# Two expert tables streamed through SBUF once, with a dense table of shares, in place of gathered expert rows

## The chip, the cores and the metric

The kernel runs on one core of one Trainium2 chip. The metric is device time in microseconds (us) of one execution; lower is better. The text names the engines as the profile does: PE is TensorE (PEld its weight loads), DVE VectorE, ACT ScalarE, POOL GpSimd, SP the engine that issues most DMAs.

## What is computed

Two model blocks run one after the other on 256 tokens of width 1024, all in f32. The first block has attention with 16 meta tokens and a state-space model (SSM) side by side, an output projection, and then the feed-forward that the change touches: for each token, 8 heads choose 16 experts each out of 128 x 128, by product keys. Cut to what matters:

```python
def peer_ffn(h, w_query, sub_keys, peer_u, peer_v):
    q = (hc @ w_query).astype(jnp.float32).reshape(PEER_CHUNK, PEER_HEADS, PEER_DK)
    s1 = jnp.einsum('chd,hkd->chk', q[..., :PEER_HALF], keys1)
    s2 = jnp.einsum('chd,hkd->chk', q[..., PEER_HALF:], keys2)
    v1, i1 = lax.top_k(s1, PEER_TOPK)
    v2, i2 = lax.top_k(s2, PEER_TOPK)
    cand = v1[..., :, None] + v2[..., None, :]
    sc, ci = lax.top_k(cand, PEER_TOPK)
    idx = i1[ci // 16] * PEER_N_KEYS + i2[ci % 16]
    g = jax.nn.softmax(sc, axis=-1)
    act = jax.nn.gelu(jnp.einsum('chkd,cd->chk', peer_u[idx], hc)) * g
    return jnp.einsum('chk,chkd->cd', act, peer_v[idx])
```

`peer_u` and `peer_v` have 16384 rows of 1024 f32 each, 67.1 MB a table; every token uses 128 rows of each. The second block has an even layer (dilated and differential attention) and an odd layer (block-sparse attention), each with its input projections of 512 columns and an output projection.

## The kernel before

The 256 tokens are two tiles of 128. All engines run hand-ordered programs: Python generators yield after each piece, and helpers such as `steps`, `beside` and `paced` (L221 to L260) interleave them, which fixes the order in each engine's queue. A queue is worked off in order; a waiting instruction holds all behind it.

Weights come in chunks of 512 columns through a ring of three buffers (`Weights`, L87; `pump`, L120): SP issues a load when the chunk three places earlier has been used.

The first block does tile 0 up to `close_mixer` (L1058) and `query` (L1136), which projects the queries in TensorE and leaves the scores of 16 key sets in `t.S`. `Peer` (L1247) is the feed-forward. `choose` picks the top 16 of each head on VectorE (`top16`, L1305); then for each of 16 heads x 16 places, 256 in all, GpSimd's `gathers` (L1491) fetch for every token its row of a joined table `peer_uv`, u and v side by side, 1 MB in all, into a slot of `expert_rows`. `vector` (L1418) takes the dot product of the u half with the token (L1426), `scalar` (L1452) makes gelu times the share of it and a diagonal matrix, and `tensor` (L1475) adds the v half into PSUM with that diagonal as the stationary operand (L1486), four products of 64 rows each.

Everything else that can run beside the gathers does: attention, SSM and closing of tile 1 (`rest`, L2743), and from step 140 on the whole second block of tile 0 (`ahead`, L2760, drawn 2.35 pieces per gather by `AHEAD`). When the last gathered row has been added, tile 1's second block runs alone (`main`, L2801). In the second block `project` (L1793) issues the projections (L1825), `stream` the attention; tile 0's `Lane` has a spare PSUM bank for `project`, tile 1's takes over tile 0's banks once that has finished, and its `turn_half` and `first_half` do half of the output projection early.

## Time and profile before

| | us |
|---|---|
| median of 3 runs (1170.03 to 1173.71) | 1171.27 |
| the profiled execution: span from first to last instruction | 1174.8 |
| PE busy in it | 955.4 |
| DVE busy in it | 733.2 |
| ACT busy in it | 535.4 |
| POOL busy in it | 297.2 |

The page gives for the profiled execution its span alone, so that is its own time here; the median of the runs lies 3.5 us lower. Busy time is what the instructions of an engine cover; a busy PE is not PE at its peak, since matmuls are pipelined. A granted clock of 1.00 is TensorE's upper level, 2.4 GHz; 0.50 would be the lower, 1.2 GHz; values between are mixtures over a stretch.

### The profile page before, as it was taken

The page shows a single profiled execution, that of the slowest core. Times are in us where ns is not written, and L with a number is a line of the kernel's source. Part 1 is how long each engine was busy: PE and PEld are TensorE (multiplying, and loading weights), DVE is VectorE, ACT ScalarE, POOL GpSimd, SP SyncE. Part 2 cuts the span into 40 slices and gives each one's busy share as a digit, 9 for nine tenths or more (in the row PEclk, how much of TensorE's full clock was granted, in tenths as well). Part 3 has the DMA queues.
Part 4 walks back from the last instruction along what each step waited for, and adds up shares of the span by engine and source line. Part 5 has one row for each costly group of instructions (what it writes and reads, how often), then busy time and mean ns, then how long its engine had stood idle before and what let it go on. Part 6 is the DMA issues. An engine that isn't in the chain of part 4 may idle for free.

```text
span 1174.8 us, 14173 instructions
## 1 busy us (share of the span) xinstructions
PE 955.4 (81%) x4746; PEld 422.0 (36%) x4746; DVE 733.2 (62%) x2006; ACT 535.4 (46%) x1409; POOL 297.2 (25%) x298
## 2 busy tenths in 40 slices
PE   4998987866767578775798977898877799999998
PEld 4765532212222222221133332223333234554564
DVE  5876665689998575557745656656667742342353
ACT  5332259733424534434564654464674732322231
POOL 0000222353444343333332223333223610000000
PEclk9898997787877888887798988999897799999998
DMA  8044898899999999999999997999998987637630
GB/s 316 12 177 153 351 391 306 324 399 388 407 380 370 426 421 425 423 422 421 415 418 425 426 424 295 424 423 419 425 424 334 421 318 299 223 144 298 233 144 19
DMA packets 51881, 395.36 MB, mean 337 GB/s; under 512 B 5808, under 2 KB 10544, under 8 KB 11616
## 3 DMA queue, kind: packets, MB, share of 16 engines
q0 software_dynamic: 37536, 270.91, 56.8%
q1 hardware_dynamic: 13696, 122.83, 26.1%
q8 instruction: 38, 0.62, 0.2%
q10 hardware_dynamic: 576, 0.72, 0.2%
q14 instruction: 35, 0.29, 0.1%
HBM read 393.38 MB, written 1.05 MB: 336 GB/s over the span
## 4 chain that ended last, share of the span: by engine, by line
PE 47%; DVE 20%; DMA 16%; ACT 12%; issue 4%; POOL 1%; SPq 0%; DVEq 0%; ACTq 0%
PE bank L1825 16%; DMA expert_rows<-in_peer_uv,peer_idx 15%; PE bank L1486 9%; DVE expert_rows L1426 7%; PE bank L1155 4%; ACT L1555 3%; PE bank L2098 2%; ACT L1464 2%; PE bank L2057 2%; DMA x_res<-in_x 2%; PE bank L708 1%; DVE r L970 1%; PE bank L1696 1%; PE bank L1732 1%; PE bank L412 1%
## 5 line engine op out<-in xcount | busy, mean ns | idle before, releaser
L1486 PE MATMUL bank<-expert_rows,peer_diag 64*64 64x512 f32 x2048 | 328.5, 731 | 132.1 <-ACT peer_diag L1471 126.3
L1501 POOL DMA_INDIRECT expert_rows<-in_peer_uv,peer_idx x256 | 284.0, 1109 | 553.7 <-PE bank L1486 504.2
L1426 DVE CUSTOM_DVE_ANT_0 expert_rows<-expert_rows,HN 128x1024 f32<-128x1024 f32 x256 | 309.4, 1221 | 103.9 <-DMA expert_rows<-in_peer_uv,peer_idx 100.9
L1825 PE MATMUL bank<-w_ring,b_xt 128*128 128x512 f32 (+1 forms) x576 | 278.4, 610 | 3.4 <-DVE b_xt L1626 3.4
L1464 ACT ACTIVATE peer_dots<-peer_dots 128x1 f32<-128x1 f32 x256 | 51.5, 201 | 329.9 <-DVE peer_dots L1426 328.7
L1486 PEld LDWEIGHTS bank<-expert_rows,peer_diag 64*64 64x64 f32 x2048 | 63.2, 150 | 311.1 <-ACT peer_diag L1471 235.3
L1825 PEld LDWEIGHTS bank<-w_ring,b_xt 128*128 128x128 f32 x576 | 101.7, 195 | 137.9 <-issue 131.2
L1471 ACT ACTIVATE peer_diag<-peer_eyes,peer_dots 128x64 f32<-128x64 f32 x256 | 89.0, 348 | 8.8 <-PE bank L1486 0.5
L1555 ACT ACT_TABLE_LOAD x58 | 74.4, 1283 | 20.9 <-DMA cols<-in_cols 5.5
L1465 ACT ACTIVATE peer_dots<-peer_dots,peer_ex 128x1 f32<-128x1 f32 x256 | 75.4, 295 | 8.3
L1464 ACT ACT_TABLE_LOAD x51 | 65.4, 1283 | 1.9 <-DVE peer_dots L1426 0.9
L1155 PE MATMUL bank<-w_ring,xt 128*128 128x512 f32 (+1 forms) x160 | 61.5, 531 | 0.0
L1909 DVE TENSOR_REDUCE b_hs<-b_sq 128x8 f32<-128x512 f32 (+1 forms) x16 | 10.4, 653 | 69.7 <-ACT b_sq L1856 69.7
L2182 ACT ACTIVATE b_s<-b_s,b_mn 128x128 f32<-128x128 f32 (+3 forms) x96 | 39.1, 419 | 26.8 <-DVE b_mn L2123 26.6
L2123 DVE CUSTOM_DVE_ANT_0 b_s<-bank,alibi 128x128 f32<-128x128 f32 (+1 forms) x80 | 24.4, 353 | 29.5 <-PE bank L2057 25.6
L1155 PEld LDWEIGHTS bank<-w_ring,xt 128*128 128x128 f32 x160 | 29.9, 196 | 35.1 <-issue 33.7
L2604 POOL DMA_DIRECT2D out<-x_res x4 | 2.3, 564 | 136.4 <-DVE x_res L1752 110.8
L2073 PE MATMUL bank<-ident,b_s 128*128 128x128 f32 (+2 forms) x124 | 22.0, 301 | 11.9 <-DVE b_pT L2138 11.2
L2138 DVE COPY b_pT<-bank 128x512 f32<-128x512 f32 (+2 forms) x28 | 17.6, 630 | 20.3 <-PE bank L2073 13.0
L1850 ACT ACTIVATE b_raw<-bank,b_ss 128x512 f32<-128x512 f32 (+1 forms) x16 | 10.5, 654 | 38.2 <-PE bank L1825 38.2
L2073 PEld LDWEIGHTS bank<-ident,b_s 128*128 128x128 f32 (+2 forms) x124 | 16.2, 152 | 32.0 <-issue 14.7
L1022 POOL COPY last<-r 128x2 f32<-128x2 f32 x16 | 3.0, 187 | 88.9 <-DVE r L970 88.9
(408 smaller groups left out, 1159.2 us busy)
## 6 DMA issues: line engine op xcount, KB each, us to landing
w_ring<-in_w_in_e SPq DMA_DIRECT2D x16, 2048.0 KB
w_ring<-in_w_in_o SPq DMA_DIRECT2D x14, 2048.0 KB
w_ring<-in_w_query SPq DMA_DIRECT2D x8, 2048.0 KB
w_ring<-in_w_out SPq DMA_DIRECT2D x4, 2048.0 KB
w_ring<-in_w_out_e SPq DMA_DIRECT2D x4, 2048.0 KB
w_ring<-in_w_out_o SPq DMA_DIRECT2D x4, 2048.0 KB
w_ring<-in_w_in SPq DMA_DIRECT2D x2, 2048.0 KB
expert_rows<-in_peer_uv,peer_idx POOLq DMA_INDIRECT x256, 16.7
```

What stands on the lines that cost most here:

```text
L1155: ins = t.pe.matmul(t.PS[4 + u % 2][:, 0:n * P], t.xt[:, k, :], t.w.at(f + i, k, c * P, (c + n) * P), start=k == 0, stop=k == KT - 1)
L1426: t.dve.tensor_tensor_reduce(u, u, t.HN[:, it // PH, :], 1.0, 0.0, ALU.mult, ALU.add, self.dots[:, it, k:k + 1]).then_inc(*self.dotted.add())
L1464: t.ach.step(t.act.activation(one, one, ACT.Gelu))
L1465: t.act.activation(one, one, ACT.Copy, scale=share).then_inc(*self.weighed.add())
L1471: t.act.activation(self.diag[:, d % self.RD, :], self.eyes[:, :], ACT.Copy, scale=one).then_inc(*self.diagd.add())
L1486: ins = t.pe.matmul(t.PS[2 * T + r][HALF * c:HALF * (c + 1), :], self.diag[tokens, d % self.RD, :], self.slot(n)[tokens, D + c * 512:D + ( ...
L1501: t.pool.indirect_dma_start(self.slot(n), None, t.dram["peer_uv"], bass.IndirectOffsetOnAxis(ap=self.idx[:, it, k:k + 1], axis=0)).then_in ...
L1555: t.act.preload_act_table_set("natural_log_exp_and_others")
L1825: ins = t.pe.matmul(pa[:, 0:n], L.xt[:, k, :], t.w.at(i, k, 0, n), start=k == 0, stop=k == KT - 1)
L2073: ins = t.pe.transpose(L.pt[0:x.m, n * P:(n + 1) * P], L.s[:, nb[id(x)] % R, n * P:n * P + x.m], t.ident[:, :])
L2123: ins = t.dve.tensor_tensor_reduce(scores(x, j), bank[id(x)][:, j * x.w:(j + 1) * x.w], bias, 1.0, 3e38, ALU.add, ALU.min, L.mn[:, column( ...
L2182: ins = t.act.activation(p, p, ACT.Exp, bias=L.mn[:, column(x, j)], scale=-1.0, **kw)
```

## The change

Gathers, dot products, diagonals and their PSUM sums go. In their place, after both tiles have been closed, `Experts` does the feed-forward for all 256 tokens at once:

- `activations` (L1361 of the new kernel): the u table passes through the weight ring in 32 chunks of 4 expert tiles, laid out so that each chunk is 128 x 4096 f32. For every tile of 128 experts 8 products of 256 columns (the tokens) give the dot product of each expert with each token; ScalarE's gelu writes them into a table `G` of 128 tiles x 256 tokens. Query 1 is woven between the first pairs, and VectorE chooses experts meanwhile.
- `share` and `turn`: the softmax of a tile's 8 heads at once, then the two key numbers and the share of each (head, place) are transposed.
- `weights` (L1397): for each token, VectorE builds a one-hot tile of the first key number times the share, GpSimd one of the second, and a product of the two on TensorE sums them into a 128 x 128 table of shares. Four tokens share a bank; VectorE multiplies it into `G`.
- `values` (L1452): the v table passes through the ring; 512 products of 512 columns sum `G` times v into four banks, which are added to the tokens.

Tile 0's second block then runs to its end (`LAG` is larger than its number of pieces), then tile 1's. `close_mixer` scales the tokens by their norm in the product that turns them. Tile 0's lane has no spare bank and no lead. Attention 1 runs beside query 0; mixing and SSM of tile 1 follow alone. Cut to its core:

```diff
-EVEN_PACE, ODD_PACE, AHEAD = (1.0, 0.8), (0.7, 0.45), 2.35
+EVEN_PACE, ODD_PACE, LAG = (1.0, 0.8), (0.7, 0.45), 100000
...
+PEER_TILES, TILES_A_CHUNK = 128, 4
+QUERY_BEHIND = (1, 3, 5, 7)
...
+LOADS += [("glu_w", 0, 512), ("w_out", 0, 512), ("w_out", 512, 512)]
+for _c in range(NCHUNK):
+    LOADS += [("peer_u", _c, CHUNK)]
+    if _c in QUERY_BEHIND:
+        LOADS += [("w_query", QUERY_BEHIND.index(_c) * CHUNK, CHUNK)]
+LOADS += [("peer_v", c, CHUNK) for c in range(NCHUNK)]
...
         for h in range(2):
-            t.pe.wait_ge(*added.at(h + 1))
             for k in range(4):
-                ins = t.pe.transpose(t.PS[6 + h][:, k * P:(k + 1) * P],
-                                     t.X[:, T, (4 * h + k) * P:(4 * h + k + 1) * P], t.ident[:, :])
+                ins = t.pe.matmul(t.PS[6 + h][:, k * P:(k + 1) * P], t.X[:, T, (4 * h + k) * P:(4 * h + k + 1) * P],
+                                  t.rdiag[:, :], start=True, stop=True)
...
-        t.act.activation(t.rstd[:, 5 + T:6 + T], t.root[:, 5:6], ACT.Exp, scale=-0.5).then_inc(*rooted.add())
-        t.rstd_ready[T] = rooted.at(5)
+        t.ach.step(t.act.activation(t.rstd[:, 5:6], t.root[:, 5:6], ACT.Exp, scale=-0.5))
+        t.act.activation(t.rdiag[:, :], t.ident[:, :], ACT.Copy, scale=t.rstd[:, 5:6]).then_inc(*rooted.add())
...
-class Peer:
+class Experts:
...
+    def activations(self, banks):
...
+        def pe():
+            t.pe.wait_ge(*t.x_turned[1])
+            for c in range(NCHUNK):
+                t.w.wait(t.pe, of[c])
+                for n in range(c * pairs, (c + 1) * pairs):
+                    if n >= 2:
+                        t.pe.wait_ge(*self.kept.at(n - 1))
+                    for x in range(2):
+                        m = (2 * (n % pairs) + x) * P
+                        for k in range(KT):
+                            ins = t.pe.matmul(banks[n % 2][:, x * SEQ:(x + 1) * SEQ], t.w.at(of[c], k, m, m + P),
+                                              t.hT[:, k, :], start=k == 0, stop=k == KT - 1)
...
+        def act():
...
+                if 2 * n in self.overlaid:
+                    t.act.wait_ge(*self.overlaid[2 * n])
+                t.act.wait_ge(*self.seen.at(n + 1))
+                gelus(t)
+                t.act.activation(t.G[:, 2 * n:2 * n + 2, :].rearrange("p i t -> p (i t)"), banks[n % 2][:, :],
+                                 ACT.Gelu).then_inc(*self.kept.add())
...
+    def weights(self, banks):
...
+        def pool():
...
+                for x in range(Q):
+                    ins = t.pool.tensor_scalar(t.hot[:, n % 2, 1, x, :], iota, self.turned[:, 1, n * Q + x:n * Q + x + 1],
+                                               None, ALU.is_equal)
...
+        def dve():
...
+                    if n >= 2:
+                        t.dve.wait_ge(*self.spread.at(n - 1))
+                    for x in range(Q):
+                        m = n * Q + x
+                        ins = t.dve.tensor_scalar(t.hot[:, n % 2, 0, x, :], iota, self.turned[:, 0, m:m + 1],
+                                                  self.turned[:, 2, m:m + 1], ALU.is_equal, ALU.mult)
+                    ins.then_inc(*self.first.add())
+                if n:
+                    t.dve.wait_ge(*self.spread.at(n))
+                    g = t.G[:, :, at(n - 1)]
+                    t.dve.tensor_tensor(g, banks[(n - 1) % 2][:, :].rearrange("p (t i) -> p i t", t=Q), g,
+                                        ALU.mult).then_inc(*self.weighed.add())
...
+        def pe():
...
+                for x in range(Q):
+                    ins = t.pe.matmul(banks[n % 2][:, x * NKEY:(x + 1) * NKEY], t.hot[:, n % 2, 0, x, :],
+                                      t.hot[:, n % 2, 1, x, :], start=True, stop=True)
...
+    def values(self, banks):
...
+                for h in range(2):
+                    ins = t.pe.matmul(banks[2 * T + h][:, :], t.G[:, i, T * P:(T + 1) * P],
+                                      t.w.at(of[c], 2 * x + h, 0, 512), start=i == 0, stop=i == PEER_TILES - 1)
...
-        self.each, self.lag, self.lead = 512 // w, 2, (3, 0)[T]
+        self.each, self.lag, self.lead = 512 // w, 2, 0
...
+    run(side_by_side(query(t, 0), attention1(t, 1)))
     t.w.pump(t.sp)
...
+    run(mix_attention(t, 1))
+    for _ in ssm(t, 1):
+        t.w.pump(t.sp)
+    run(close_mixer(t, 1))
...
+    for n, _ in enumerate(peer.activations((t.PS[0], t.PS[1]))):
+        t.w.pump(t.sp)
+        if n > 2:
+            next(asked, None)
+        next(chosen, None)
...
+    run(peer.weights((t.PS[2], t.PS[3])))
...
+    for _ in itertools.islice(one, LAG):
+        pass
+    run(side_by_side(one, two))
```

The order of instructions moves most in TensorE's queue. Before, from the start of tile 0's second block on (L1603), four products per gathered row (L1486) alternate with that block's projections (L1825):

```order
L1486 MATMUL bank<-expert_rows,peer_diag 64x512 x72
L1603 MATMUL bank<-ident,x_res 128x128 x8
L1486 MATMUL bank<-expert_rows,peer_diag 64x512 x8
L1825 MATMUL bank<-w_ring,b_xt_1418 128x512
L1486 MATMUL bank<-expert_rows,peer_diag 64x512 x4
L1825 MATMUL bank<-w_ring,b_xt_1418 128x512 x2
```

Now the same engine has, from the last woven query product on, the u table (L1377), the turning of the lists (L1348), the shares (L1445), the v table (L1465), and only then tile 0's second block (L1574, L1796):

```order
L1377 MATMUL bank<-hT,w_ring 128x256 x720
L1348 MATMUL bank<-ident,peer_e 128x128 x2
L1348 MATMUL bank<-ident,peer_sc 128x128
...
L1445 MATMUL bank<-hot 128x128 x256
L1465 MATMUL bank<-w_ring,G 128x512 x512
L1574 MATMUL bank<-ident,x_res 128x128 x8
L1796 MATMUL bank<-w_ring,b_xt_5433 128x512 x24
```

What ran beside the gathers now stands behind 1792 products of the feed-forward in the same queue. VectorE's queue in the stage of the shares, from the end of tile 1's choice on (`hot` holds the one-hot tiles, `peer_turned` the transposed lists, `G` the activations):

```order
L1298 TENSOR_REDUCE peer_e<-peer_pairs 128x2x16
L1319 COPY peer_top<-peer_sc 128x8
L1320 TENSOR_TENSOR peer_sc<-peer_sc,peer_top 128x128
L1324 TENSOR_REDUCE peer_sums<-peer_sc 128x8
L1325 RECIPROCAL peer_inv<-peer_sums 128x8
L1326 TENSOR_TENSOR peer_sc<-peer_sc,peer_inv 128x128
L1355 COPY peer_turned<-bank 128x3x128 x2
L1428 TENSOR_SCALAR hot<-rows,peer_turned 128x128 x8
L1434 TENSOR_TENSOR G<-bank,G 128x128x4
L1428 TENSOR_SCALAR hot<-rows,peer_turned 128x128 x4
```

The last two rows repeat for all 64 groups. The choice, which stood between the dot products of gathered rows before, now stands in one piece ahead of this.

## Rows read from the trace of the kernel before

**Rows 1.** The page's first sections: span, busy time of each engine, the gathers' DMA queue.

```profile
span 1174.8 us, 14173 instructions
...
PE 955.4 (81%) x4746; PEld 422.0 (36%) x4746; DVE 733.2 (62%) x2006; ACT 535.4 (46%) x1409; POOL 297.2 (25%) x298
...
q0 software_dynamic: 37536, 270.91, 56.8%
```

**Rows 2.** Three stretches; us, busy PE, PEld, DVE, ACT, POOL (instructions), clock, DMA share, GB/s.

```profile
252.00:961.00 709.00, 551.00 (x2850) 196.97 (x2846) 483.77 (x1277) 352.42 (x963) 241.64 (x219) 0.86 0.99 406
964.30:1172.30 208.00, 197.24 (x804) 108.04 (x804) 77.13 (x226) 59.94 (x169) 5.17 (x10) 0.98 0.51 196
990.00:1140.00 150.00, 143.39 (x625) 79.57 (x624) 57.82 (x167) 45.54 (x124) 1.41 (x3) 1.00 0.57 218
```

**Rows 3.** TensorE by line and shape; xcount of records | busy us, mean ns | idle before, releaser.

```profile
L1155 PE MATMUL bank<-w_ring,xt 128*128 128x512 f32 x96 | 44.4, 611 | 0.0
...
L1155 PE MATMUL bank<-w_ring,xt 128*128 128x256 f32 x64 | 17.3, 410 | 0.0
...
L1178 PE MATMUL bank<-keys,qT 128*128 128x128 f32 x64 | 10.2, 299 | 3.0 <-ACT qT L1208 2.5 <-issue 0.5
...
L359 PE MATMUL bank<-x_t,w_ring 128*128 128x128 f32 x64 | 7.4, 277 | 0.0
...
L1083 PE MATMUL bank<-ident,x_res 128*128 128x128 f32 x16 | 2.6, 283 | 0.4 <-DVE x_res L1117 0.4
```

**Rows 4.** The chain that ended last: start us, duration us, engine, tile, line, records.

```profile
50.13 7.34 PE bank L359 x64
...
116.21 3.71 PE bank L1155 x16
...
1061.50 19.15 PE bank L1825 x44
```

**Rows 5.** ScalarE's timeline in close_mixer of tile 0: start us, us, what.

```profile
115.50 1.06 ACT L1102 ACTIVATE HN<-x_res 128x1024 f32<-128x1024 f32 x1 [2.55 <-DVE x_res L1117]
...
117.01 0.20 ACT L1107 ACTIVATE rstd<-root 128x1 f32<-128x1 f32 x1
```

**Rows 6.** ScalarE by line and shape.

```profile
L1464 ACT ACT_TABLE_LOAD x51 | 65.4, 1283 | 1.9 <-DVE peer_dots L1426 0.9
...
L1200 ACT ACTIVATE qs<-bank,rstd 128x512 f32<-128x512 f32 x6 | 4.0, 668 | 0.0
...
L769 ACT ACTIVATE diagd<-ident,cols 128x128 f32<-128x128 f32 x4 | 1.3, 385 | 0.0
```

**Rows 7.** VectorE's timeline in the last steps of the SSM of tile 0.

```profile
96.09 0.45 DVE L961 TENSOR_TENSOR a<-bank,cos 128x288 f32<-128x288 f32 x1
...
98.87 0.80 DVE L970 TENSOR_TENSOR_SCAN r<-small,v 128x144 f32<-128x144 f32 x2
...
105.48 0.87 DVE L1009 TENSOR_SCALAR mT<-zs,cols 128x128 f32<-128x128 f32 x4
```

**Rows 8.** VectorE's instructions on the choice's scratch tile, whole span.

```profile
0.00:1174.80 1174.80, 111.34 (x393) 0.89 0.83 337
```

**Rows 9.** VectorE by line and shape.

```profile
L1752 DVE TENSOR_TENSOR x_res<-bank,x_res 128x512 f32<-128x512 f32 x4 | 2.8, 692 | 12.0 <-PE bank L1732 12.0
...
L1009 DVE TENSOR_SCALAR mT<-zs,cols 128x128 f32<-128x128 f32 x8 | 1.8, 304 | 0.1
L1930 DVE TENSOR_SCALAR b_sq<-b_sq 128x512 f32<-128x512 f32 x4 | 1.7, 426 | 7.6 <-ACT b_gate L1866 7.6
```

**Rows 10.** GpSimd by line and shape.

```profile
L1586 POOL COPY e_K<-o_KS 128x256 f32<-128x256 f32 x1 | 0.4, 400 | 0.1
...
L2521 POOL COPY o_kc<-phi_pe 128x32 f32<-128x32 f32 x1 | 0.2, 221 | 0.0
```

**Rows 11.** TensorE's costliest line from 964.3 to 1172.3 us.

```profile
L1825 PE MATMUL bank<-w_ring,b_xt 128*128 128x512 f32 (+1 forms) x256 | 117.2, 594 | 2.0 <-DVE b_xt L1626 2.0
```

**Rows 12.** The page's costliest group of instructions.

```profile
L1486 PE MATMUL bank<-expert_rows,peer_diag 64*64 64x512 f32 x2048 | 328.5, 731 | 132.1 <-ACT peer_diag L1471 126.3
```

More of the change, by code:

```diff
@@ L705, in pe @@
             t.pe.wait_ge(*placed.at(1))
[L706 removed]
+            t.w.wait(t.pe, f[c])
             for k in range(4):
[L708 removed]
+                ins = t.pe.matmul(banks[c][:, :], turned_to[:, k, :], t.w.at(f[c], k, 0, 512), start=k == 0,
                                   stop=k == 3)
@@ L1183, in pe @@
         yield from project(0)
-        yield from score(0)
-        yield from project(1)
-        for u in range(1, NQ):
+        for u in range(NQ):
             if u + 1 < NQ:
@@ L1223, in act @@
         yield from wait_for(0)
-        copy(0)
-        place(0)
-        yield
-        keep(0)
-        yield
-        yield from wait_for(1)
-        for u in range(1, NQ):
+        for u in range(NQ):
             copy(u)
@@ new lines, in __init__ @@
+        self.sc, self.e = room.sb("peer_sc", [P, NI, TOPK]), room.sb("peer_e", [P, 2, NI, TOPK])
+        self.pairs = room.sb("peer_pairs", [P, 2, TOPK, TOPK])
+        self.turned = room.sb("peer_turned", [P, 3, SEQ])
+        self.chosen, self.shared, self.expd, self.laid, self.placed = (
+            t.sem(f"peer_{x}") for x in ("chosen", "shared", "expd", "laid", "placed"))
+        self.seen, self.kept, self.first, self.second, self.spread, self.weighed = (
+            t.sem(f"peer_{x}") for x in ("seen", "kept", "first", "second", "spread", "weighed"))
@@ new lines, in turn, with dve @@
+    def turn(self, T, bank):
+        t = self.t
+        heads = slice(T * PH, (T + 1) * PH)
+        lists = (self.e[:, 0, heads, :], self.e[:, 1, heads, :], self.sc[:, heads, :])
+        def pe():
+            t.pe.wait_ge(*self.chosen.at((T + 1) * PH))
+            t.pe.wait_ge(*self.shared.at(2 * T + 2))
+            for n, a in enumerate(lists):
+                ins = t.pe.transpose(bank[:, n * P:(n + 1) * P], a.rearrange("p h k -> p (h k)"), t.ident[:, :])
+            ins.then_inc(*self.laid.add())
+            yield
+        def dve():
+            yield
+            t.dve.wait_ge(*self.laid.at(T + 1))
+            t.dve.tensor_copy(self.turned[:, :, T * P:(T + 1) * P],
+                              bank[:, 0:3 * P].rearrange("p (n m) -> p n m", n=3)).then_inc(*self.placed.add())
+            yield
+        return steps(pe(), dve())
@@ L1581, in join @@
     t, joined = L.t, L.sem("joined")
+    t.pool.wait_ge(*L.done["x"])
     for n, (of, to, ready) in enumerate(pairs):
+        while ready not in L.other.done:
+            yield
         t.pool.wait_ge(*L.other.done[ready])
@@ L2211, in woven @@
     for _, _, needs in stage:
-        while not all(x() if callable(x) else x in L.done for x in needs):
-            next(lane, None)
-            yield
         owed += rate
@@ L2219, in woven @@
         yield
+        while not all(x() if callable(x) else x in L.done for x in needs):
+            next(lane, None)
+            yield
     for _ in lane:
@@ L2732, in both_blocks @@
     t.w.pump(t.sp)
-    asked, started = query(t, 0), peer.begin()
-    for _ in range(7):
-        next(asked)
-    next(started)
-    for _ in range(7):
-        next(asked)
-    next(started)
-    t.w.pump(t.sp)
-    t.pool.wait_ge(*t.heads_ready[1])
-    peer.gathers(0, peer.FEW)
-    rest = paced((lambda: asked, 2.0), (lambda: attention1(t, 1), 1.0), (lambda: mix_attention(t, 1), 1.0), (lambda: ssm(t, 1), 1.1),
-                 (lambda: close_mixer(t, 1), 1.0), (lambda: query(t, 1), 0.7))
@@ new lines, in both_blocks @@
+    wanted = [("w_in_e", c, 512) for c in (0, 512, 1024)]
+    for n, _ in enumerate(peer.values([t.PS[4 + i] for i in range(4)])):
+        t.w.pump(t.sp)
+        if n == 48:
+            t.sp.wait_ge(*peer.summed.at(24))
+            for T in range(QT):
+                src = slice(0, 2 * P) if T else slice(P, 2 * P)
+                for a, m in ((t.bias[T][:, :, :], dram["alibi"][:, :, src]), (t.count[T][:, :], dram["count"][:, src]),
+                             (od.cbias[T][:, :, :], dram[f"cbias{T}"])):
+                    t.sp.dma_start(a, m).then_inc(t.bias_in, 16)
+                if T == 0:
+                    for a, m in ((od.pe_in[:, :, :], "phi_pe"), (od.w2[:, :, :], "phi_w2")):
+                        t.sp.dma_start(a, dram[m]).then_inc(t.bias_in, 16)
+        if wanted and t.w.open() and t.w.next == len(t.w.loads):
+            t.w.ahead(0, *wanted.pop(0))
@@ new lines, in both_blocks @@
+    while wanted and t.w.open():
+        t.w.ahead(0, *wanted.pop(0))
+    for L, at in zip(lanes, (2, 4)):
+        L.done["x"] = peer.total.at(at)
+    one = second_block(lanes[0], (lambda: lambdas(t, ev), lambda: even_layer(lanes[0], ev, EVEN_PACE[0]),
+                                  lambda: odd_layer(lanes[0], od, ODD_PACE[0])), out)
+    two = second_block(lanes[1], (lambda: even_layer(lanes[1], ev, EVEN_PACE[1]),
+                                  lambda: beside(odd_layer(lanes[1], od, ODD_PACE[1]),
+                                                 positions(t, od, peer.total.at(4), lanes[0]), 1.0)), out)
```

576 lines of the change are left out of this document (215 added, 361 removed).

## Prediction

> **What bounds the kernel now.** I read the page's first sections to see which resource is near its limit, then a table of stretches, then single durations. The page shows no engine at its limit over the whole span: TensorE 955.4 us of 1174.8, VectorE 733.2, and 270.91 MB gathered through the software queue [rows 1]. By stretch it is plainer. From 252 to 961 us the 16 DMA engines are 99% busy at 406 GB/s while TensorE is busy 551 of 709 us [rows 2]: there the gathers of expert rows end last, and tile 0's whole second block hides beside them. In the last 208 us TensorE is busy 197 us, at a granted clock of 0.98, and DMA half idle: tile 1's second block is bound by TensorE. So a change that trades gather traffic for products trades the resource that is short in the long stretch for the one that is short everywhere else.
>
> **What one f32 product costs.** This price carries the sum. The program issues 32 products at L359, 48 of 512 columns and 32 of 256 at L1155; the trace counts 64, 96 and 64 matmul records [rows 3]. Each such product leaves two records, and both must be paid. A transpose leaves one: 16 at L1083 in the program, 16 in the rows. Dense stretches then give: 16 records of 256 columns in 3.71 us, so 0.46 us a product, with one latency still in it; 44 records of 512 in 19.15 us, so 0.87 us a product; 64 of 128 columns in 7.34 us, 0.23 us [rows 4]. Half of the 512-column price is 0.435, so a 256-column product lies between 0.435 and 0.465; I take 0.45.
>
> **The sum, stage by stage**, on the clock of the profiled execution.
>
> (1) Up to tile 0's query nothing moves except in close_mixer: the turning of the tokens now waits for their norm. Now it runs right behind the last addition and the query starts at 116.2; the norm's square starts at 115.50 and its last step at 117.01 [rows 5]. Add a 0.39 us copy for rdiag [rows 6], eight products of 0.23 instead of transposes of 0.16, and the eviction: about +4.5, so 121. VectorE's scaled copy of the tokens goes, but nothing waited for it there.
>
> (2) Query 0 beside attention 1: 32 products at 0.87, 16 transposes at 0.16, 16 score products at 0.32 (10.2 us over 64 records [rows 3]), 36 us; attention adds eight products of 272 columns (near 0.48), 16 transposes, 16 products of 64 columns (0.23 at most) and a few for the meta tokens, 12 to 15 us. TensorE takes them in one queue; with the single query bank I take 52 us: 173.
>
> (3) The attention half of the output projection: eight products (7 us), one eviction before, one addition after, 10 us: 184 with the hand-overs.
>
> (4) SSM of tile 1, now alone instead of among gathers. One of its 16 steps on VectorE, where nothing else was mixed in, runs from 96.09 to 98.87, 2.78 us, and from the last scan at 98.87 to the end of the four scalings at 106.35 it is 7.5 us [rows 7]. 16 x 2.78 + 7.5 = 52: 236.
>
> (5) close_mixer for tile 1, from the same rows as (1): 7.4 us of products, the addition, the norm, turning and eviction, 14: 250.
>
> (6) The activations: 1024 products of 256 columns, 461 us. Query 1 is woven into the same queue, 36 us more, and 2 for the start: 749. Hidden here: ScalarE's 64 evictions at 0.67 [rows 6] against 7.2 us of products for each; the choice of experts, which costs VectorE 111 us in the rows on its scratch tile and at most some 160 in all [rows 8], against 499; and the DMA, 36 loads of 128 x 4096 f32, 2.1 MB, some 5.2 us each at the 406 GB/s of [rows 2] against 14.4 us of products per chunk. If the choice were late, ScalarE would wait at its pair 50 or 54, some 400 us into the stage; it is not near.
>
> (7) Behind the last activation: eviction 0.67, a table load 1.28 [rows 6], one Exp, a sum, a reciprocal and a product, six transposes, two copies: 6 us: 755.
>
> (8) The shares, 64 groups of four tokens, with TensorE nearly idle (four 128-column products, 0.9 us a group). VectorE has four TENSOR_SCALAR of 128 columns, 0.22 each when four follow one another (1.8 us over 8), and one 512-column product out of a bank, 0.69 [rows 9]: 1.6, with two waits 1.7. GpSimd builds the other four one-hot tiles; between 0.22 us for 32 columns and 0.40 for 256 [rows 10] one costs 0.30 or a little more, 1.2 a group. No row shows these two side by side. If they overlap fully a group takes 1.7 (109 us), if everything goes in turn 2.8 (179 us). I take 2.2, the middle: 141 us, 896. The rows show VectorE's TENSOR_SCALAR between SBUF tiles at 426 ns for 512 columns where the product of two inputs takes 692 [rows 9], so it runs at 1.6 times the rate. The Trainium skill (SBUF — State Buffer, section Who interferes with whom) says that such an instruction takes the port pair which GpSimd also needs and that the later of the two blocks until the other has ended; by that rule 109 us is out of reach, and the sum would have 134 to 179 us here. No row here tests it.
>
> (9) The values: 512 products of 512 columns at 0.87, 445 us, and 2 for a slow start: 1343. DMA again needs about a third of that.
>
> (10) Tile 0's second block. It hid beside gathers; now nothing else runs. In tile 1's stretch 128 products of its projections (256 records) take 117.2 us [rows 11], 0.92 each with what is woven between; all 160 make 147, and TensorE's other work there is 197 - 147 = 50. Tile 0 has the same 160 and fewer keys, so at most that: 193 if packed, with 46 for the rest. But tile 0 loses its spare bank, so after each of 16 jobs TensorE waits for the eviction (about 1.4, some of it covered), and it does not use the early half-projection: I add 37 us: 230, ending at 1573. Bounds 195 (packed) and 245.
>
> (11) Tile 1's second block has the same program and cover as now: from 964.3 to the span's end, 210.5 us [rows 2]. End: 1784.
>
> What the change removes is inside (6) to (10): 256 gathers with the 328.5 us of products that spread their rows [rows 12], and the dot products and evictions around them. None of it is subtracted twice: the stretch from 250 to 961 us, 711 us, becomes 1323. Against the profiled 1174.8 that is +609. The runs' median of 1171.3 lies 3.5 lower, so I predict 1780 us.
>
> **Rivals.**
> *The shares in turn (0.17).* GpSimd and VectorE build their one-hot tiles strictly one after the other and the product waits as well: 2.8 a group, +38, 1818 us. For it: the faster form above; the Trainium skill's rule on the shared port pair, named there, would do this. Against it: the eviction product reads a bank, and GpSimd can start the next group under it.
> *Tile 0 packs as well as tile 1 does (0.15).* 195 instead of 230: 1745 us. For it: tile 1's stretch has TensorE busy 197 of 208. Against it: that tile has the second bank and the early half.
> *The clock (0.08).* Over 900 us of products end to end the granted clock falls short. From 990 to 1140 it was 1.00 at 143 busy of 150 us [rows 2], which speaks against it; in stretches with pauses it was 0.86, which is what would follow if the products stall on something I overlook. At 0.94 on average (6) and (9) get 58 us longer: 1838.
> *The other side: faster (0.02).* Everything hangs on the price of a product. The stretch that replaces 711 us must shrink by 612. It would if the table products took one column per cycle in a single record, a quarter of the price: 906 us become 227 and the kernel ends near 1100. The point from which this decides is about 0.15 us for 256 columns. Every f32 product in the rows except transposes leaves two records at full price, so only an untold difference in how the table products are built could bring this.
> A tie would need a price close to that point too: 0.01.
>
> **Numbers.** The forecast itself has 0.57. Its own bounds are 109 to 179 us for the shares, 195 to 245 for tile 0, 0.435 to 0.465 a product in (6), and some 12 us for (1) to (5). Together with the rivals that gives 1700 to 1885 us; what lies outside is a worse clock, a GpSimd one-hot of far more than 0.4 us, or the other side. A difference of 0.3%, 3.5 us, is about what a measurement of this kernel can tell from none. Faster 0.02, same 0.01, slower 0.97.
>
> **What would show it.** TensorE: 2048 records at the line of the activations, about 460 us, and 1024 at the line of the values, about 445, both at a clock of 1.00. DMA: about 134 MB from the two tables, the engines near a third busy there, no software queue. Between the two stretches 110 to 180 us with TensorE near idle and VectorE alternating four short and one long instruction. Tile 0's second block standing alone for 195 to 245 us before tile 1's of 210. I am wrong if a 256-column product averages under 0.4 us, if the shares take over 200 us, or if the two second blocks together take under 390.

## The result and the profile after

| | before | with the change |
|---|---|---|
| median of the runs, us | 1172.26 (1170.03 to 1173.71, 4 runs) | 1781.51 (1778.44 to 1785.70, 4 runs) |
| profiled execution, span, us | 1174.8 | 1777.1 |

The ratio is 1.521, 95% interval 1.518 to 1.525: the change makes the kernel slower by half, 609 us. The forecast was 1780. The sum held, but not every term of it did: two of them were off by about 20 us, in opposite directions.

The page of the changed kernel, its first lines and the DMA queue of the weight ring (answers to [rows 1]):

```profile
span 1777.1 us, 15870 instructions
...
PE 1607.5 (90%) x6244; PEld 1033.6 (58%) x6244; DVE 534.9 (30%) x1718; ACT 239.2 (13%) x581; POOL 163.4 (9%) x298
...
q1 hardware_dynamic: 22912, 257.05, 39.2%
```

TensorE is busy 652 us longer; the 271 MB of gathered rows are gone, and the ring moves 134 MB more. The stretches of the changed kernel, cut at the stages of the prediction (columns as in [rows 2]):

```profile
0.00:119.40 119.40, 93.73 (x583) 66.68 (x583) 80.82 (x230) 46.73 (x102) 6.88 (x30) 0.96 0.45 169
119.40:247.50 128.10, 97.15 (x472) 58.98 (x472) 55.51 (x169) 22.60 (x60) 0.00 (x0) 0.80 0.29 106
247.50:725.90 478.40, 477.16 (x2159) 407.80 (x2160) 137.73 (x551) 47.75 (x79) 0.00 (x0) 1.00 0.43 156
725.90:732.60 6.70, 1.32 (x8) 0.71 (x7) 3.53 (x12) 2.19 (x3) 2.53 (x5) 0.80 0.82 286
732.60:882.30 149.70, 107.35 (x513) 93.56 (x513) 114.68 (x314) 0.00 (x0) 147.69 (x252) 0.70 0.01 2
882.30:1321.40 439.10, 439.10 (x1023) 194.47 (x1024) 1.57 (x3) 0.00 (x0) 0.00 (x0) 1.00 0.43 153
1321.40:1569.20 247.80, 196.06 (x686) 104.20 (x685) 64.15 (x217) 63.21 (x175) 0.61 (x1) 0.90 0.47 175
1569.20:1777.00 207.80, 195.61 (x805) 107.24 (x803) 76.95 (x225) 56.75 (x162) 5.65 (x11) 0.98 0.50 192
```

Read them in two passes. First the third and sixth lines: 917 us in which TensorE is busy with hardly a gap at a granted clock of 1.00, and DMA is 43% busy. That is where the time went: the resource that was full before, DMA at 0.99 [rows 2], is more than half idle, and products of both tables fill TensorE instead. Then the other lines: in the fifth TensorE is not the bound (POOL, GpSimd, is busy 147.7 of 149.7 us), and in the seventh and eighth the two tiles' second blocks differ by 40 us although they do nearly the same.

| step of the prediction | forecast, us | measured, us | difference |
|---|---|---|---|
| (1) to tile 0's query | 121 | 119.4 | -1.6 |
| (2) to (5) attention 1, mix, SSM and closing of tile 1 | 129 | 128.1 | -0.9 |
| (6) activations and query 1 | 499 | 478.4 | -20.6 |
| (7) softmax and turning | 6 | 6.7 | +0.7 |
| (8) shares | 141 | 149.7 | +8.7 |
| (9) values | 447 | 439.1 | -7.9 |
| (10) tile 0's second block | 230 | 247.8 | +17.8 |
| (11) tile 1's second block | 211 | 207.8 | -3.2 |

The price of a product, TensorE by line and shape, and two long pieces of the chain that ended last (start, duration):

```profile
L1377 PE MATMUL bank<-hT,w_ring 128*128 128x256 f32 x2048 | 447.2, 380 | 0.8 <-DVE hT L1136 0.8
L1465 PE MATMUL bank<-w_ring,G 128*128 128x512 f32 x1024 | 439.7, 592 | 0.8 <-DVE G L1434 0.8
```

```profile
415.48 310.82 PE bank L1377 x1440
...
882.30 439.75 PE bank L1465 x1024
```

The program issues 1024 and 512 products; the records are twice that, as read from [rows 3]. 720 products of 256 columns in 310.82 us are 0.432 us each, 512 of 512 columns in 439.75 us are 0.859. So the terms (6) and (9) were high because 0.45 and 0.87 came from runs of 8 to 22 products with an end in them [rows 4]; a stretch without an end costs less.

### The profile page after: what moved, and what is told of

Same layout as the page of the kernel before. It is cut to its first block, busy times and chain, and to the rows that moved or that the text cites. A ratio compares the mean times of both kernels' runs of the same rounds, so it can differ in the third digit from the quotient of the medians.

```text
span 1777.1 us, 15870 instructions
## 1 busy us (share of the span) xinstructions
PE 1607.5 (90%) x6244; PEld 1033.6 (58%) x6244; DVE 534.9 (30%) x1718; ACT 239.2 (13%) x581; POOL 163.4 (9%) x298
## 4 chain that ended last, share of the span: by engine, by line
PE 79%; DVE 5%; ACT 3%; issue 3%; DMA 0%; POOL 0%; DVEq 0%; ACTq 0%; POOLq 0%
PE bank L1465 25%; PE bank L1377 25%; PE bank L1796 14%; PE bank L1445 5%; PE bank L1167 2%; PE bank L2028 1%; PE bank L2069 1%; DVE hot L1428 1%; PE bank L1667 1%; PE bank L1703 1%; PE bank L2044 1%; PE bank L934 1%; DVE G L1434 1%; PE bank L2224 1%; PE bank L1082 1%
## 5 line engine op out<-in xcount | busy, mean ns | idle before, releaser
L1377 PE MATMUL bank<-hT,w_ring 128*128 128x256 f32 x2048 | 447.2, 380 | 0.8 <-DVE hT L1136 0.8
L1465 PE MATMUL bank<-w_ring,G 128*128 128x512 f32 x1024 | 439.7, 592 | 0.8 <-DVE G L1434 0.8
L1377 PEld LDWEIGHTS bank<-hT,w_ring 128*128 128x128 f32 x2048 | 390.0, 191 | 57.6 <-issue 3.8
L1465 PEld LDWEIGHTS bank<-w_ring,G 128*128 128x128 f32 x1024 | 194.5, 190 | 245.4 <-issue 244.4
L1796 PE MATMUL bank<-w_ring,b_xt 128*128 128x512 f32 (+1 forms) x576 | 265.1, 599 | 27.4 <-ACT b_sq L1827 10.9
L1414 POOL TENSOR_SCALAR hot<-rows,peer_turned 128x128 f32<-128x128 f32 x256 | 150.2, 609 | 629.4 <-DVE peer_turned L1355 629.4
L1796 PEld LDWEIGHTS bank<-w_ring,b_xt 128*128 128x128 f32 x576 | 104.4, 194 | 137.2 <-issue 127.2
L1445 PE MATMUL bank<-hot 128*128 128x128 f32 x512 | 107.3, 376 | 44.0 <-issue 31.4
L1445 PEld LDWEIGHTS bank<-hot 128*128 128x128 f32 x512 | 93.6, 274 | 57.9 <-issue 38.0
L1428 DVE TENSOR_SCALAR hot<-rows,peer_turned 128x128 f32<-128x128 f32 x256 | 78.1, 367 | 0.1
L1167 PE MATMUL bank<-w_ring,hT 128*128 128x512 f32 x128 | 58.2, 597 | 5.7 <-ACT qs L1207 3.6
L1434 DVE TENSOR_TENSOR G<-bank,G 128x512 f32<-128x512 f32 x64 | 44.1, 690 | 35.0 <-PE bank L1445 34.9
L2044 PEld LDWEIGHTS bank<-ident,b_s 128*128 128x128 f32 (+2 forms) x124 | 15.9, 147 | 19.3 <-issue 13.0
```

What stands on the lines that cost most here:

```text
L1167: ins = t.pe.matmul(asks[u % NB][:, 0:n * P], t.hT[:, k, T * P:(T + 1) * P], t.w.at(f[i], k, c * P, (c + n) * P), start=k == 0, stop=k == ...
L1377: ins = t.pe.matmul(banks[n % 2][:, x * SEQ:(x + 1) * SEQ], t.w.at(of[c], k, m, m + P), t.hT[:, k, :], start=k == 0, stop=k == KT - 1)
L1414: ins = t.pool.tensor_scalar(t.hot[:, n % 2, 1, x, :], iota, self.turned[:, 1, n * Q + x:n * Q + x + 1], None, ALU.is_equal)
L1428: ins = t.dve.tensor_scalar(t.hot[:, n % 2, 0, x, :], iota, self.turned[:, 0, m:m + 1], self.turned[:, 2, m:m + 1], ALU.is_equal, ALU.mult)
L1434: t.dve.tensor_tensor(g, banks[(n - 1) % 2][:, :].rearrange("p (t i) -> p i t", t=Q), g, ALU.mult).then_inc(*self.weighed.add())
L1445: ins = t.pe.matmul(banks[n % 2][:, x * NKEY:(x + 1) * NKEY], t.hot[:, n % 2, 0, x, :], t.hot[:, n % 2, 1, x, :], start=True, stop=True)
```

## The experiments

Each kernel is the changed one with one edit, unless said otherwise. Single runs of the changed kernel scatter from 1778.4 to 1785.7, so differences in the total are worth what the stage in question shows; both are given.

### What paces the shares: GpSimd alone

```diff
-                    for x in range(Q):
+                    for x in range(Q if n < 2 else 0):
                         m = n * Q + x
                         ins = t.dve.tensor_scalar(t.hot[:, n % 2, 0, x, :], iota, self.turned[:, 0, m:m + 1],
...
-                t.pe.wait_ge(*self.first.at(n + 1))
+                t.pe.wait_ge(*self.first.at(min(n, 1) + 1))
```

> VectorE builds its four one-hot tiles in the first two of the 64 groups only, the other groups reuse those, so their shares are left out; GpSimd builds all of its own and VectorE still multiplies each bank into G. Theory A (GpSimd's one-hot costs 0.60 us by itself and paces the stage): the stage of the shares stays at 150 us, 64 x 4 x 0.60 = 154 at most 4 less, and the one-hot stays at 600 ns. Rival B (VectorE's one-hot tiles hold GpSimd up): with VectorE down from 1.85 to 0.69 us a group GpSimd's one-hot falls to 0.30 to 0.40 us and the stage to 80 to 105 us, the whole kernel by 45 to 70.

Measured: 1778.8 us, no change; the stage from GpSimd's first one-hot tile to the first product of the values takes 729.2 to 879.9, 150.7 us (730.1 to 882.3, 152.2 us, in the changed kernel by the same marks). GpSimd's line in the changed kernel, and in this one:

```profile
L1414 POOL TENSOR_SCALAR hot<-rows,peer_turned 128x128 f32<-128x128 f32 x256 | 150.2, 609 | 629.4 <-DVE peer_turned L1355 629.4
```

```profile
L1414 POOL TENSOR_SCALAR hot<-rows,peer_turned 128x128 f32<-128x128 f32 x256 | 147.8, 603 | 627.8 <-DVE peer_turned L1355 627.8
```

0.61 us with VectorE's 78 us of one-hot tiles beside it, and 0.60 without. Theory A holds: the price is GpSimd's own, and 256 of them back to back are the stage. Rival B falls. What VectorE costs GpSimd shows in single tiles alone (shortest, median and longest in ns, in the changed kernel and in this one):

```profile
L1414 POOL TENSOR_SCALAR hot<-rows,peer_turned x256: 595/602/717, 730.1 to 879.7; 128x128 f32<-128x128 f32 x128
```

```profile
L1414 POOL TENSOR_SCALAR hot<-rows,peer_turned x256: 593/602/615, 729.2 to 876.4; 128x128 f32<-128x128 f32 x128
```

The medians are the same, and the longest tile is 0.1 us longer beside VectorE.

### What paces the shares: VectorE alone

```diff
-            for n in range(N):
+            for n in range(2):
                 if n % (N // QT) == 0:
                     t.pool.wait_ge(*self.placed.at(n * Q // P + 1))
...
-                t.pe.wait_ge(*self.second.at(n + 1))
+                t.pe.wait_ge(*self.second.at(min(n, 1) + 1))
```

> The mirror of it: GpSimd builds its four one-hot tiles in the first two groups only, the others reuse those, so their shares are left out. Theory A: VectorE then paces the stage, and its one-hot costs what it costs beside GpSimd, 4 in 1.16 us, so a group takes 1.16 + 0.69 = 1.85 us, 118 us for the stage (up to 131 if TensorE's 2.05 us a group at the lower clock gets in between): the kernel is 20 to 32 us shorter. Rival B (the two hold each other up): four in 0.88 us as in four TENSOR_SCALAR of the kernel before, 1.57 to 1.65 us a group, 100 to 106 us, 44 to 50 us shorter.

Measured: 1736.5 us. The stage runs from 732.2 to 839.4, 107 us, below theory A's 118 and 1 us above rival B's upper end; the kernel is 45 us shorter than the changed kernel's median, as rival B had it. By its numbers, then, rival B came nearer, but not by its reason, as follows. Ninety microseconds of the stage in the changed kernel, with GpSimd alone and with VectorE alone, in this order (columns as in [rows 2]):

```profile
740.00:830.00 90.00, 63.55 (x309) 55.44 (x308) 69.18 (x192) 0.00 (x0) 90.00 (x155) 0.71 0.00 1
```

```profile
740.00:830.00 90.00, 61.07 (x315) 53.19 (x314) 26.98 (x39) 0.00 (x0) 90.00 (x157) 0.77 0.00 1
```

```profile
740.00:830.00 90.00, 64.33 (x445) 53.85 (x446) 90.00 (x278) 0.00 (x0) 0.00 (x0) 1.00 0.00 1
```

In the first two GpSimd is busy 90.00 of 90 us, in the third VectorE is. That VectorE's group takes 1.62 us and not 1.85 does not speak for the two engines holding each other up: the expectation had added the 1.16 us that four one-hot tiles cover in the records to the 0.69 of the product, but records of one engine overlap at their ends. From start to start four one-hot tiles take 1.02 us and the product 0.60. The next two runs show the same pace with GpSimd at work: five one-hot tiles and the product repeat every 1.88 us, which is 1.62 + 0.26, and four with the product every 1.63.

### One one-hot tile moved to VectorE

```diff
-                for x in range(Q):
+                for x in range(Q - 1):
                     ins = t.pool.tensor_scalar(t.hot[:, n % 2, 1, x, :], iota, ...
...
+                    ins = t.dve.tensor_scalar(t.hot[:, n % 2, 1, Q - 1, :], iota, self.turned[:, 1, m:m + 1],
+                                              None, ALU.is_equal)
```

> One of GpSimd's four one-hot tiles of a group is built by VectorE instead (3 and 5). Theory A (GpSimd's own 0.60 us paces the stage; VectorE alone needs 1.62 us a group, as the run with VectorE alone showed): GpSimd needs 1.80, VectorE 1.62 + 0.26 = 1.88 and some 0.15 to 0.3 more beside GpSimd, so 1.9 to 2.15 us a group, 122 to 138 us instead of 150, the kernel 12 to 28 us shorter. Rival B' (VectorE's TENSOR_SCALAR is held up whenever GpSimd writes): five at 0.34 plus 0.69 and a wait, 2.4 or more: no gain.

Measured: 1756.3 us; the stage 734.7 to 859.0, 124 us, 1.94 a group. As theory A has it, at its lower end: GpSimd is busy nearly throughout with three tiles a group at 0.64, VectorE with five, and a group takes 1.88 us once under way (columns as in [rows 2]):

```profile
740.00:840.00 100.00, 63.99 (x420) 53.60 (x418) 99.57 (x318) 0.00 (x0) 98.46 (x159) 0.96 0.00 1
```

### Two one-hot tiles moved to ScalarE

```diff
+        def act():
...
+                for x in range(Q - 2, Q):
+                    m = n * Q + x
+                    t.ach.mark(t.act.activation(t.hot[:, n % 2, 1, x, :], iota, ACT.Square, bias=self.turned[:, 1, m:m + 1],
+                                                scale=-1.0))
+                t.ach.wait()
+                for x in range(Q - 2, Q):
+                    ins = t.act.activation(t.hot[:, n % 2, 1, x, :], t.hot[:, n % 2, 1, x, :], ACT.Exp, scale=-1000.0)
```

> Two of GpSimd's four one-hot tiles of a group come from ScalarE, which is idle in this stage: Square of (key number - position), then Exp of -1000 times that, 1 where equal and 0 elsewhere. Theory A: GpSimd needs 2 x 0.60 = 1.20, ScalarE four instructions of 128 columns, 0.24 to 0.39 each, 1.0 to 1.6, VectorE 1.62 to 1.9: VectorE becomes the bound, 1.65 to 1.95 us a group, 106 to 125 us, the kernel 25 to 44 us shorter. Rival: the hand-over between three builders and TensorE at its lower clock (2.05 us a group) paces it, 131 us, 19 shorter.

Measured: 1737.1 us; the stage 735.2 to 843.1, 108 us, 1.63 a group once under way. A group of it in the timeline (start, duration, engine and line, tiles; in brackets what it waited for):

```profile
790.20 0.69 ACT L1446 ACTIVATE hot<-rows,peer_turned 128x128 f32<-128x128 f32 x2 [0.42 <-PE bank L1462]
790.26 1.30 POOL L1415 TENSOR_SCALAR hot<-rows,peer_turned 128x128 f32<-128x128 f32 x2 [0.33 <-PE bank L1462]
790.49 0.68 DVE L1435 TENSOR_TENSOR G<-bank,G 128x512 f32<-128x512 f32 x1
790.63 0.97 PEld L1462 LDWEIGHTS bank<-hot 128*128 128x128 f32 x8 [0.66 <-issue]
790.66 1.13 PE L1462 MATMUL bank<-hot 128*128 128x128 f32 x8 [0.50 <-DVE hot L1429]
790.93 0.51 ACT L1450 ACTIVATE hot<-hot 128x128 f32<-128x128 f32 x2
791.09 1.11 DVE L1429 TENSOR_SCALAR hot<-rows,peer_turned 128x128 f32<-128x128 f32 x4
...
792.11 0.68 DVE L1435 TENSOR_TENSOR G<-bank,G 128x512 f32<-128x512 f32 x1
```

Three engines build at once, GpSimd and ScalarE each wait for TensorE, VectorE's rows have no wait. VectorE is the new bound, at the pace that it has with GpSimd idle: 791.09 to its next product at 792.11 are again 1.02 us for four tiles. GpSimd's tile rose from 0.61 to 0.65 us on average beside the busier VectorE and ScalarE; more contention than that does not show.

### The second bank of tile 0's lane given back

```diff
-        self.each, self.lag, self.lead = 512 // w, 2, 0
+        self.each, self.lag, self.lead = 512 // w, 2, (3, 0)[T]
...
+    lanes[0].spare = t.PS[6]
...
+    lanes[0].free[1] = peer.total.at(3)
...
+    t.pe.wait_ge(*lanes[0].free[1])
```

> Undoes one part of the change: tile 0's lane gets its second PSUM bank and its lead of 3 back. Theory S (tile 0's second block is longer than tile 1's because each projection waits for ScalarE to empty the one bank): the 19 us of TensorE's waits for b_sq, b_gate, b_sig and the V copies at the line of the projections go, and with fewer pauses part of the clock (0.90) comes back: tile 0's second block falls from 248 to 220 to 232 us, the kernel by 16 to 28. Rival R (what waits next is the chain over b_mixed, the scores and ScalarE's table loads, and the bank only moves the wait): under 8 us.

Measured: 1768.6 us, 10 shorter than the profiled run of the changed kernel and 13 shorter than its median; tile 0's second block from 1326.8 to 1561.0, 234 us against 247.8. TensorE's waits in that block in the changed kernel, and with the bank (us in total, times, longest):

```profile
PE bank L1796 <- ACT b_sq L1827: 10.9, 8, 1.8
PE bank L1742 <- DVE b_mixed L2351: 7.0, 1, 7.0
PE bank L1796 <- ACT b_gate L1832: 4.0, 2, 2.4
```

```profile
PE bank L1742 <- DVE b_mixed L2351: 7.1, 1, 7.1
PE bank L2044 <- DVE b_pT L2109: 5.1, 2, 4.3
PE bank L2069 <- DVE b_o L2135: 3.5, 2, 1.8
```

The waits for ScalarE at the projections are gone, as theory S has it; some of them came back as waits of the score groups (L2044, L2028), and the granted clock did not rise (0.90 before, 0.88 now). 13.6 us in the block lies between the two theories' figures: S named the right waits and was too high by a few us. The run gives back bank and lead together; what each is worth alone is not shown.

### Tile 1 without its early half, and without its second score bank

```diff
-        L.early = "finished" in L.other.done
+        L.early = False
```

> Tile 1 also loses the early half of its output projections, as tile 0 has none. Theory E (the early half fills TensorE's wait for the last mixed rows, 7.0 and 3.0 us in tile 0): tile 1's second block grows from 208 to 214 to 222 us. Rival: the half is only moved and costs the same elsewhere, under 3 us.

and, in another kernel,

```diff
-        return T == 1 and "finished" in L.other.done
+        return False
```

> Tile 1 gets one bank for its scores instead of two, and no second projection bank is taken from it. Theory N (the second score bank hides VectorE's and ScalarE's steps between two score groups; tile 0 waits 5.1 + 3.5 + 2.6 us there): tile 1's second block grows by 6 to 14 us. Rival: the softmax chain on VectorE and ScalarE sets the pace with either number of banks, under 3 us.

Measured: tile 1's second block takes 226.2 us without the early half (1571.5 to 1797.7) and 218.1 without the second score bank (1575.5 to 1793.6), instead of 207.8:

```profile
1571.50:1797.70 226.20, 203.72 (x805) 112.42 (x803) 76.55 (x223) 56.86 (x162) 5.66 (x11) 0.92 0.47 176
```

```profile
1575.50:1793.60 218.10, 208.19 (x805) 114.40 (x803) 77.61 (x225) 57.16 (x162) 5.66 (x11) 0.98 0.48 183
```

Theory E holds, with more than it expected: TensorE then waits 6.0 and 3.0 us for the last mixed rows, as tile 0 does, and the clock of the block falls from 0.98 to 0.92. Theory N has the size right and the cause wrong. Without the second score bank TensorE is busy 12.6 us longer (208.2 for 195.6) and idle 2.3 us less, so no step of VectorE or ScalarE came to the surface in its queue. The time is in the score products themselves; TensorE's line of the scores over 256 keys in tile 1's stretch, and the first of their groups in the timeline, with the bank and without:

```profile
L2028 PE MATMUL bank<-e_K,b_Q 64*128 64x256 f32 x80 | 11.3, 401 | 0.5 <-issue 0.5
...
1595.61 1.13 PE L2028 MATMUL bank<-e_K,b_Q 64*128 64x256 f32 x8
```

```profile
L2028 PE MATMUL bank<-e_K,b_Q 64*128 64x256 f32 x80 | 22.5, 401 | 0.1
...
1601.93 1.13 PE L2028 MATMUL bank<-e_K,b_Q 64*128 64x256 f32 x4
```

A record lasts 401 ns in both, but with the bank eight of them take 1.13 us and without it four do. With two banks the products of two groups of heads are issued in turn, one group on the first 64 rows of the stationary operand and the other on the last 64 (`score`, L2012, and `head`, with its offset of 64 for odd heads), and they run side by side. Rows and banks change together in this edit; which of them allows it is not shown. Tile 1 keeps its second projection bank in this run.

So what tile 1 has over tile 0 is worth 18.4 us for the early half and 10.3 for the score bank; with 13.6 for tile 0's projection bank and lead these are 42 of the 40 us between the two blocks. They need not add exactly, since tile 1 also has more keys.

### The second blocks interleaved

```diff
-EVEN_PACE, ODD_PACE, LAG = (1.0, 0.8), (0.7, 0.45), 100000
+EVEN_PACE, ODD_PACE, LAG = (1.0, 0.8), (0.7, 0.45), 40
```

> Tile 1's second block starts 40 of tile 0's 254 pieces behind it, so that the two interleave in every queue. Theory T (the second blocks are 455 us with TensorE busy 391 in them; what is lost is TensorE's waiting on one tile's own chain, which the other tile can fill): 400 to 425 us for both, the kernel 30 to 55 us shorter. Rival U (tile 1 loses its second bank and the early half of its output projection, since both need tile 0 finished, and two tiles' steps in one in-order queue hold each other up): 445 to 490 us, between 10 shorter and 35 longer.

> The same with 150 pieces between the tiles. Theory T: the overlapped part is some 104 of 254 pieces, so about 40% of the gain of the shorter lag, 12 to 25 us shorter. Rival U: tile 1 still loses bank and early half for most of its run, between 8 shorter and 25 longer.

Measured: 1777.9 us with 40 and 1782.4 with 150, no change that single runs can tell. With 40 both blocks take 447.3 us (1329.2 to 1776.5) against 455.6, with 150 458.3. Theory T falls, rival U holds. TensorE's longest waits with 40:

```profile
PE bank L1796 <- ACT b_sq L1827: 13.7, 13, 1.7
PE bank L1796 <- DMA w_ring<-in_w_in_e: 8.0, 2, 4.2
PE bank L1796 <- DMA w_ring<-in_w_in_o: 7.6, 2, 7.0
```

The waits for b_mixed shrink (7.0 to 3.4), but tile 1 now waits for its single projection bank as tile 0 does, and 15.6 us of waits for weight chunks are new; its score products lose the second bank as well (TensorE is busy 36.6 us at their line, L2028, for both tiles, instead of 28.1). What the overlap gives at one wait, it takes at the next.

### What a cheaper product would bring

```diff
+def upper(a):
+    return a.bitcast(BF16)[..., 1::2]
...
-                            ins = t.pe.matmul(banks[n % 2][:, x * SEQ:(x + 1) * SEQ], t.w.at(of[c], k, m, m + P),
-                                              t.hT[:, k, :], ...
+                            ins = t.pe.matmul(banks[n % 2][:, x * SEQ:(x + 1) * SEQ], upper(t.w.at(of[c], k, m, m + P)),
+                                              upper(t.hT[:, k, :]), ...
```

and the same in the products of the v table.

> The 1024 products of the u table and the 512 of the v table read only the upper 16 bits of each f32 number of both operands, as bf16; the lower bits are left out of these products. This tests the price that the prediction rests on and the point from which its faster rival would decide. Theory P (f32 costs two records of two passes each, the stationary load is hidden): one record a product, 0.11 us for 256 columns and 0.21 for 512, so TensorE needs 110 + 31 us and 109 us and the loads pace both stages: 36 x 5.2 = 187 and 32 x 5.2 = 166 us, the kernel ends at 1777 - 478 - 440 + 187 + 166 = 1212. Rival Q (the stationary load of 0.19 us shows when the product is that short): 1024 x 0.19 + 31 = 226 for the first stage, 166 for the second, 1251. Rival W (the price is in the columns and not in the number of bits): no change, 1777.

Measured: 1258.9 us. TensorE by line and shape, and two pieces of the chain:

```profile
L1382 PE MATMUL bank<-hT,w_ring 128*128 128x256 bf16 x1024 | 124.6, 278 | 45.0 <-DMA w_ring<-in_peer_u 23.1 <-ACT G L1397 21.1 <-DVE hT L1141 0.8
L1470 PE MATMUL bank<-w_ring,G 128*128 128x512 bf16 x501 | 123.9, 398 | 37.7 <-DMA w_ring<-in_peer_v 36.0 <-DVE G L1439 1.2
```

```profile
306.47 1.81 PE bank L1382 x16
...
313.94 13.32 DMA w_ring<-in_w_query
```

One record a product, and 16 in 1.81 us: 0.113 each, a quarter of 0.432, below the 0.15 from which the prediction's faster rival was to decide. Theory P has the price right. The stages are longer than it said, and not by rival Q's stationary load: the v table takes 160 us at 404 GB/s, DMA's pace, but the u table takes 231 instead of 187, with 23 us of waits for its own chunks, 22 for the query's weights in the same ring and 21 at one place where ScalarE may not write G yet because the choice of experts, 138 us of VectorE's work, is late. So with products at a quarter of the price, the lower bits left out, the changed kernel is still 88 us slower than the kernel before.

### The gains together

Both edits, ScalarE's help and the second bank:

> ScalarE's help with the one-hot tiles and the second bank of tile 0's lane together. If the two gains lie in different stretches and neither collides with the other, they add: 43 us for the shares (150.7 to 108) and 10 to 13 for tile 0's second block: 1722 to 1730 us. Rival: the table that ScalarE needs for its Exp, or its queue, delays the start of tile 0's second block, 1732 to 1740. Either way far above the 1171 of the kernel before.

Measured: 1719.5 us median (1718.7 to 1719.9, 4 runs), 2.5 below the expected span and 1.468 times the kernel before (1.465 to 1.471): 62 us faster than the change as it was, and 548 slower than before. Tile 0's second block takes 233.4 us, the shares 108: each as in its own run, so they do not collide. And the same with quarter-price products:

> Quarter-price products (upper 16 bits of both operands in the products of the two tables, the lower bits left out) with the two gains above. If the price of a product were what decides the sign, as the prediction's faster rival had it, this would end well below 1171. By the run with the upper halves alone (1259, of which 150 shares, 231 the u table held up by its loads and by the choice of experts, 160 the v table at the DMA's pace) it ends at 1259 - 43 - 10 = 1200 to 1212: still slower.

Measured: 1196.5 us, just below the expected span and still 2.2% above the 1171.0 of the kernel before in that series. No version tried beats the kernel before.

## Why the prediction was right, point by point

**What bounds it, and the price.** Right, and it carries the result. It rests on the doubled records of [rows 3]: whoever took the 16 records in 3.71 us for 16 products would have had 0.23 us for 256 columns, half of what they take. The 16-bit run shows the other side of it: single records of 0.113 us, where each of the two f32 records takes 0.216. The products of the two tables are 887 us of TensorE (447.2 + 439.7), where 711 us were to be replaced in all, before shares, query and the second blocks come on top. This alone is enough for the sign.

**Step (6), 21 us high.** Two terms were mis-sized: the product (0.45 for 0.432 to 0.437, 14 us) and what is woven in, 478.4 - 447.2 = 31 us instead of 38. The price in the longest stretch, 0.432, lies just under the bounds 0.435 to 0.465, the stage's average of 0.437 just inside. Hidden work was hidden as forecast: the choice took VectorE 138 us of 478, the chunks kept DMA 43% busy.

**Step (8), 9 us low, and right for a wrong reason.** The prediction took 0.30 us for GpSimd's one-hot tile, from copies [rows 10], and let the middle between full overlap and none stand for the rest. Neither end is what happens. The tile costs 0.60, twice that; VectorE and GpSimd overlap fully; and 4 x 0.60 paces the group. The two errors met at 2.34 us a group beside the forecast 2.2, which is luck; the prediction itself had named a tile of far more than 0.4 us as a thing that would take the result out of its range. Nor is TensorE near idle there, as it was to be: it is busy 107 of 150 us, at a granted clock of 0.70, and paces nothing. The sum "everything in turn" was 2.8, so the rival of shares in turn is out by time as well as by mechanism: VectorE waits 35 us for banks there, it is not the one that is late. The rule of the Trainium skill that was weighed there (SBUF — State Buffer, section Who interferes with whom: whichever of the two takes the shared port pair first blocks the other until it ends) has no effect on the time of the stage: GpSimd's 256 tiles run back to back at 0.60 with or without VectorE's, and VectorE's four take 1.02 us with GpSimd idle, or busy 71 of 90 us as in the run with ScalarE's help. The page ties the rule to VectorE's two-port modes. Whether these instructions enter one no run here shows; neither does one show what lengthens single tiles, GpSimd's longest from 0.615 us alone to 0.717 beside VectorE, VectorE's from 0.418 alone to 0.545 beside GpSimd. What would have helped stands in another place of the Trainium skill (GPSIMD Engine Reference, the introduction): ordinary elementwise work is roughly twice as fast on VectorE. The trace agrees and goes further, 0.60 against 1.02 / 4 = 0.26, 2.3 times.

**Step (10), 18 us low and 3 us above its upper bound.** The prediction added 37 us to a packed 193 for the single projection bank and the unused early half. TensorE is busy 196.1 us there, so the packed part held; its pauses are 51.7 us and not 37. The bank was sized at 16 x 1.4 = 22 us less its cover; with the lead it is worth 13.6. The early half was left with what remained; it is worth 18.4 in tile 1. The second score bank, 10.3 us in tile 1, was not in the step at all, and what it gives is not cover but products side by side: that tile 1 takes over tile 0's score bank stands in the code of both kernels, and the packed 193 was read from a tile that had it. The rival that tile 0 packs as well as tile 1 falls with this.

**Steps (1) to (5), (7), (9) and (11)** came within 1.6, 0.9, 0.7, 7.9 and 3.2 us. TensorE's granted clock was 1.00 in both table stages, so the rival of the clock falls there. It was lower where TensorE waits: 0.70 in the shares, 0.59 in tile 1's SSM alone; since other engines pace those, it cost little.

**The rival on the other side** had a wrong condition. It said that at a quarter of the price the kernel would end near 1100, by taking 679 us off. The run gives 1259, because the loads, the query's weights and the choice, all hidden at 0.43 us a product, come to the surface at 0.11. Down to 0.113 us, below the 0.15 that it named, there is no point from which the price alone decides; with the two gains it is 1197. So the chance of 0.02 was rather too high than too low.

**The total.** The misses are -20.6, -7.9, -3.2, -2.5 and +17.8, +8.7, +0.7; they sum to -7 on the profiled execution, and the median lies 4.4 above that one, where the prediction subtracted 3.5. A total within 0.1% is owed to this; the terms were good to 5% (tables), 6% (shares) and 7% (tile 0).

## What to carry to other kernels

Count the records of a product before pricing it, and price long stretches from the longest stretch in the trace, not from short ones with an end in them. Before trading gathers for a dense pass, ask what the engine of the dense pass has to spare in that very stretch: here TensorE already did 551 of 709 us of work beside the gathers; at most 329 of these went with them, and 887 of table products came. When one engine's price falls, ask what it was hiding: each table stage here had a second limit, at 231 of 478 us and at 160 of 439.

## What was not expected of the hardware

GpSimd's comparison of 128 columns with one number per partition takes 0.60 us, more than its copy of 256 columns (0.40 [rows 10]), and it hardly matters what VectorE does beside it (0.60 to 0.65). The granted clock was 0.71 from 740 to 830 us of the changed kernel, among the shares, and 1.00 in the same stretch with VectorE alone; eight records of the shares took 1.13 us at the upper level and 2.05 at the lower. And two groups of score products, one on the first and one on the last 64 rows of the stationary operand, each into a bank of its own, took the time of one: eight records in 1.13 us, where four from one group took 1.13 as well.
